# Pool history, gate rows and sample states in a fused decoder layer, and the place of one gate product in each job

## The diff under test

The history tensors get rows of 24 in place of 15, laid out as they are in SBUF, and all four groups have their own place (where the gate buffers TAS were); they are loaded and stored once each. The first gate row has a buffer of its own, A0ROW, and is issued ahead of the pool inputs. The first four merge weights are cast by GpSimd rather than by ScalarE; the next two follow ScalarE's last pool eviction. The last block column of the merge computes its five A products ahead of its five B products, XR[0] lies on the pool output, and its load is issued after those A products, behind the w_out units and ahead of the feed-forward ones. In the jobs the first gate product and its tanh come behind the decay product and the copy of the keys, and the states of a sample job are in two halves, the second behind the output-gate and second gate product.

```diff
@@ -39,11 +39,11 @@
     d_wd = din("wd", [16, 128, 1408])
     d_small = din("small", [128, 64])
     d_consts = din("consts", [128, NCONS])
-    d_spT = din("spT", [128, 4, 16, 15])
+    d_spT = din("spT", [128, 4, 16, 24])
     d_shg = din("shg", [16, 8, 128, 128])
     o_yT = dout("yT", [128, 8, NT])
     o_zpp = dout("zpp", [128, 4, 15])
-    o_zps = dout("zps", [128, 4, 16, 15])
+    o_zps = dout("zps", [128, 4, 16, 24])
     o_nhp = dout("nhp", [8, 128, 128])
     o_nhs = dout("nhs", [16, 8, 128, 128])
     d_x1 = nc.dram_tensor("x1s", [128, 8, NT], F32, kind="Internal").ap()
...
@@ -86,6 +86,7 @@
         SPL = v3(carve(24, BF16), 3)
         wbf_off = apos[0]
         WBF = [carve(2048, BF16) for _ in range(NWB)]
+        tas_off = apos[0]
         TAS = [carve(512, F32) for _ in range(4)]
         STG = [None] * NSTG
         for i in reversed(range(2)):
...
@@ -142,7 +143,9 @@
         ZP = [carve(528, F32) for _ in range(3)]
         PA, PB = [carve(528, F32) for _ in range(2)]
         MT = [carve(512, BF16) for _ in range(4)]
-        ZPS = [v3(carve(16 * 24, F32), 16) for _ in range(2)]
+        ZPSA = carve_at(tas_off, 4 * 16 * 24, F32)
+        ZPS = [v3(ZPSA[:, g * 384:(g + 1) * 384], 16) for g in range(4)]
+        A0ROW = carve_at(mrg_off + 2 * 2 * NT, NT, F32)
         PAS, PBS = [v3(carve(16 * 24, F32), 16) for _ in range(2)]
         T16 = carve(16, F32)
         m_end = apos[0]
...
@@ -150,7 +153,7 @@
         GROW = [carve_at(ut_off + i * 4 * NT, NT, F32) for i in range(4)]
 
         x2_off = mrg_off + 34816
-        XR = [v3(carve_at(yhg_off, 4096, F32), 8), v3(carve_at(yhg_off + 16384, 4096, F32), 8), v3(carve_at(g_off, 4096, F32), 8)]
+        XR = [v3(carve_at(g_off, 4096, F32), 8), v3(carve_at(yhg_off, 4096, F32), 8), v3(carve_at(yhg_off + 16384, 4096, F32), 8)]
         RBQ = [carve_at(x2_off + 12288 + i * 1024, 512, BF16) for i in range(8)]
         TS1 = carve_at(x2_off + 12288 + 8192, 1024, F32)
 
...
@@ -303,10 +306,10 @@
         for it in range(NJ + LAGY + 1):
             if it < NJ:
                 ring("q", it, "qs", it + 1)
+            if it + 1 < NJ:
+                ring("f", it + 1, "th", it + 2)
             if gfill(it, 0) is not None:
                 ring("gt", gfill(it, 0), "gt", gfill(it, 0) + 1)
-            if it + 1 < NJ:
-                ring("f", it + 1, "th", it + 2)
             if it < NJ:
                 ring("g", it, "sg", it + 1)
             if gfill(it, 1) is not None:
...
@@ -332,14 +335,23 @@
 
 
         HQ = [("b", j, ti) for j in range(2) for ti in range(5)] + [("a", j, ti) for j in range(2) for ti in range(5)]
-        HQ += [(ab, j, ti) for j in range(2, 8) for ti in range(5) for ab in "ab"]
+        HQ += [(ab, j, ti) for j in range(2, 7) for ti in range(5) for ab in "ab"] + [(ab, 7, ti) for ab in "ab" for ti in range(5)]
         HX = {key: x for x, key in enumerate(HQ)}
         HBANK = [(0, 1, 2, 7)[x % 4] for x in range(10)] + [x % 8 for x in range(10, 80)]
         for x, (ab, j, ti) in enumerate(HQ):
             freed[UI[("m" + ab, j)]] = ("mg", x + 1)
         NTM = 8
-        tm_free = lambda x: x - 9 if x < 20 else 11 + (x - 20) // 2
+        MADD, tm_free = [], {}
+        for x in range(10, 80):
+            ab, j, ti = HQ[x]
+            if j < 2 or ab == "b":
+                MADD.append(x)
+                tm_free[x] = len(MADD)
+                if j >= 2:
+                    tm_free[HX[("a", j, ti)]] = len(MADD)
         ROWS = [("a", 0), ("a", 1)] + [(ab, j) for j in range(2, 8) for ab in "ab"]
+        GBUF = [A0ROW] + [GROW[(r - 1) % 4] for r in range(1, 14)]
+        GSEM = [("gl4", 16)] + [("gl%d" % ((r - 1) % 4), 16 * ((r - 1) // 4 + 1)) for r in range(1, 14)]
         zb = [("z", q) for q in range(8)] + [("h", 0), ("z", 8), ("z", 9), ("z", 10), ("h", 1), ("z", 11), ("z", 12), ("h", 2), ("z", 13)]
         zb += [("z", 14), ("z", 15), ("h", 3), ("z", 16), ("h", 4), ("z", 17), ("h", 5), ("z", 18), ("z", 19)] + [("h", x) for x in range(6, 10)]
         ZB, ypos = [], {zb.index(("z", min(19, y + 4 + y // 10))): y for y in range(13)}
...
@@ -455,21 +467,24 @@
                     m = e.matmul(PS[3][:, t_], lhsT=KT[i % 2][:, t_], rhs=Q2[i % 2][:, t_], start=True, stop=True)
                 m.then_inc(s["att"], 1)
 
-            def states(i):
+            def states(i, part):
                 h, t = HJ[i]
-                e.wait_ge(s["kc"], i + 1)
-                e.wait_ge(s["vt"], i + 1)
-                if i:
-                    e.wait_ge(s["st"], ST0[i])
-                    if h:
-                        e.wait_ge(s["sa"], 4 * h)
+                if part == 0:
+                    e.wait_ge(s["kc"], i + 1)
+                    e.wait_ge(s["vt"], i + 1)
+                    if i:
+                        e.wait_ge(s["st"], ST0[i])
+                        if h:
+                            e.wait_ge(s["sa"], 4 * h)
                 if t < 4:
+                    if part:
+                        return
                     for c in range(8):
                         e.matmul(PS[5 + c % 2][:, (c // 2) * 128:(c // 2 + 1) * 128], lhsT=KTT[(c % 2) * 64:(c % 2 + 1) * 64, c // 2, :],
                                  rhs=VT[i % 3][(c % 2) * 64:(c % 2 + 1) * 64, c // 2, :], start=True, stop=True).then_inc(s["kv"], 1)
                 else:
                     e.wait_ge(s["vx"], h + 1)
-                    for g in range(4):
+                    for g in (2 * part, 2 * part + 1):
                         if g >= 2:
                             e.wait_ge(s["sa"], 4 * h + g - 1)
                         e.matmul(PS[5 + g % 2][:, :], lhsT=KTT[g * 32:(g + 1) * 32, 0, :], rhs=VX[g * 32:(g + 1) * 32, :, :],
...
@@ -583,20 +598,22 @@
                     c0, n = TILES[t]
                     qf, vo = v3(wslot(UI[("q", h)]), 8), v3(wslot(UI[("v", h)]), 8)
                     mm8(rbank("q", i)[:, :n], qf, 0, UT, c0, n, s["pq"])
-                if gfill(it, 0) is not None:
-                    gate_in(gfill(it, 0))
                 if 0 <= it - 1 < NJ:
                     scores(it - 1)
                 if i + 1 < NJ:
                     decay_in(i + 1)
+                if gfill(it, 0) is not None:
+                    gate_in(gfill(it, 0))
                 if 0 <= it - 1 < NJ:
-                    states(it - 1)
+                    states(it - 1, 0)
                 if i < NJ:
                     bk = rbank("g", i)
                     unit_ready(UI[("v", h)])
                     mm8(bk[:, :n], vo, 128, UT, c0, n, s["pg"])
                 if gfill(it, 1) is not None:
                     gate_in(gfill(it, 1))
+                if 0 <= it - 1 < NJ:
+                    states(it - 1, 1)
                 if 0 <= it - 2 < NJ:
                     outs(it - 2)
                 if i < NJ:
...
@@ -789,12 +806,12 @@
                         if isS[i - 2]:
                             e.wait_ge(s["qx"], HJ[i - 2][0] + 1)
                     e.activation(out=QS[i % 2][:, :n], in_=PS[RI[("q", i)] % NRING][:, :n], func=AF.Silu).then_inc(s["qs"], 1)
-                if gfill(it, 0) is not None:
-                    gate_out(gfill(it, 0))
                 if 0 <= it - 1 < NJ:
                     copy_kt(it - 1)
                 if i + 1 < NJ:
                     decay_f(i + 1)
+                if gfill(it, 0) is not None:
+                    gate_out(gfill(it, 0))
                 if i < NJ:
                     e.wait_ge(s["pg"], i + 1)
                     if i >= 3:
...
@@ -817,9 +834,7 @@
                             e.wait_ge(s["po"], 5 * h)
                         e.activation(out=S0B, in_=S0, func=AF.Copy).then_inc(s["s0b"], 1)
 
-            done[0] = mb0
-            e.wait_ge(s["cast"], mb0)
-            cast_to(mb0)
+            done[0] = UI[("ma", 2)]
 
             def pool_evict(q):
                 g, ti = q // 5, q % 5
...
@@ -838,8 +853,8 @@
                     e.activation(out=ZP[zi % 3][:, 16:16 + n], in_=PS[5 + q % 2][:, :n], func=AF.Copy).then_inc(s["za"], 1)
                 else:
                     e.wait_ge(s["z"], q + 1)
-                    e.wait_ge(s["zsl%d" % (g % 2)], 16 * (g // 2 + 1))
-                    e.activation(out=ZPS[g % 2][:, :, 16:24], in_=s3(PS[5 + q % 2][:, 0:128]), func=AF.Copy).then_inc(s["za"], 1)
+                    e.wait_ge(s["zsl"], 16)
+                    e.activation(out=ZPS[g][:, :, 16:24], in_=s3(PS[5 + q % 2][:, 0:128]), func=AF.Copy).then_inc(s["za"], 1)
 
             def pool_scale(y):
                 g, (c0, n) = y // 5, TILES[y % 5]
...
@@ -850,8 +865,9 @@
             for k, (kind, x) in enumerate(ZB):
                 if kind == "z":
                     pool_evict(x)
-                    if x in (2, 4, 6):
-                        cast_to(mb0 + x // 2)
+                    if x == 19:
+                        e.wait_ge(s["cast"], UI[("ma", 2)])
+                        cast_to(UI[("mb", 2)])
                 elif kind == "y":
                     pool_scale(x)
```

(76 more changed lines are left out.)

## The computation

```python
mod = silu(c) @ w_ada + b_ada
shift1, scale1, gate1, shift2, scale2, gate2 = split(mod)
u = x * (1 + scale1) + shift1
z = u @ w_in       # -> pool | q | f | i | out_gate | gate_A | gate_B
# A: trailing means over windows 2, 4, 8, 16 on four groups of 128 channels
#    (the 15 rows of history come first), minus the token, one 128x128 map
#    per group, one scale per channel; the last 15 rows are an output
# B: per head (8 heads of 128) a recurrence in chunks
f = lb + (1 - lb) * sigmoid(f_in)
S_t = diag(f_t) @ S_{t-1} + (1 - f_t) * i_t^T
o_t = S_t^T @ silu(q_t)         # then RMSNorm per head, times silu(out_gate)
merged = sigmoid(gate_A) * (A @ w_a) + sigmoid(gate_B) * (B @ w_b)
x = LayerNorm(ALPHA * x + gate1 * (merged @ w_out))
h = x * (1 + scale2) + shift2
x = LayerNorm(ALPHA * x + gate2 * ((silu(h @ w_gate) * (h @ w_up)) @ w_down))
```

## Baseline

| what | before |
| --- | --- |
| time, median of 3 runs | 1447.3 us (1445.98 to 1451.41) |
| profiled execution, its own time | 1463.78 us |
| its slowest core, span | 1462.2 us |
| TensorE busy | 1235.3 us (84%) |
| VectorE busy | 727.9 us (50%) |
| ScalarE busy | 553.0 us (38%) |
| GpSimd busy | 230.4 us (16%) |
| DMA | 198.75 MB in 96358 packets, 21600 of them under 512 B |

### Its profile

The page is one execution under the profiler, slowest core; times in us unless marked ns, Lnnn a source line. Parts: engine busy times, 40 slices in busy tenths (PEclk is TensorE's granted clock), DMA queues, the critical chain, the costliest instruction groups (busy, mean ns, idle before and its releaser), DMA issues.

```text
span 1462.2 us, 27154 instructions; the slowest of 8 cores (1434.0 to 1462.2 us)
## 1 busy us (share of the span) xinstructions
PE 1235.3 (84%) x8920; PEld 656.2 (45%) x8920; DVE 727.9 (50%) x1509; ACT 553.0 (38%) x910; POOL 230.4 (16%) x188
## 2 busy tenths in 40 slices
PE   1467989998998989767795986999999999899993
PEld 0234545564655555423342443454444444344453
DVE  0467575686768677558352477532222221133445
ACT  4224344444535445223112654523323232523333
POOL 0014131332233133100452022100000000000000
PEclk9878778899999999979798998899999999999995
DMA  9942536272635536178888433422212112713212
GB/s 275 309 162 75 149 118 186 89 214 87 216 112 162 171 123 207 65 93 21 250 282 271 149 116 115 160 83 105 87 58 87 50 60 92 259 60 116 72 59 73
DMA packets 96358, 198.75 MB, mean 136 GB/s; under 512 B 21600, under 2 KB 46304, under 8 KB 85472
## 3 DMA queue, kind: packets, MB, share of 16 engines
q1 hardware_dynamic: 96224, 197.02, 44.9%
HBM read 151.92 MB, written 45.09 MB: 135 GB/s over the span
## 4 chain that ended last, share of the span: by engine, by line
PE 68%; DMA 11%; DVE 8%; issue 6%; ACT 5%; SPq 1%; DVEq 0%; ACTq 0%
PE PS L425 49%; PE PS L698 9%; PE PS L606 4%; DVE arena L916 3%; DMA arena<-wma 3%; DVE arena L917 2%; DMA arena<-wd 2%; DVE arena L973 2%; DMA arena<-wada 2%; DMA arena<-wo 1%; ACT arena L720 1%; DVE arena L922 1%; DMA arena<-xT 1%; PE PS L519 1%; DMA arena<-win 1%
## 5 line engine op out<-in xcount | busy, mean ns | idle before, releaser
L425 PE MATMUL PS<-arena 128*128 128x512 bf16 (+1 forms) x4320 | 889.0, 365 | 81.7 <-ACT arena L720 24.7
L425 PEld LDWEIGHTS PS<-arena 128*128 128x128 bf16 x4320 | 394.3, 101 | 512.8 <-issue 192.1
L916 DVE TENSOR_TENSOR arena<-arena,PS 128x512 bf16<-128x512 f32 (+3 forms) x230 | 174.5, 764 | 249.5 <-PE PS L425 221.2
L917 DVE SCALAR_TENSOR_TENSOR arena<-PS,arena 128x512 f32<-128x512 f32 (+2 forms) x146 | 98.6, 686 | 224.9 <-PE PS L698 103.1
L917 DVE SCALAR_TENSOR_TENSOR arena<-arena,PS 128x128 f32<-128x128 f32 (+1 forms) x336 | 135.1, 408 | 106.9 <-PE PS L468 40.7
L698 PE MATMUL PS<-arena 128*128 128x512 bf16 (+1 forms) x880 | 178.4, 364 | 1.3 <-DVE arena L916 0.7
L720 ACT ACTIVATE arena<-arena 128x2048 bf16<-128x2048 f32 (+3 forms) x68 | 103.8, 1530 | 127.9 <-DMA arena<-wma 58.9
L884 ACT ACTIVATE arena<-PS 128x512 f32<-128x512 f32 (+1 forms) x110 | 58.4, 532 | 210.4 <-PE PS L425 207.8
L698 PEld LDWEIGHTS PS<-arena 128*128 128x128 bf16 x880 | 81.6, 103 | 83.0 <-issue 10.3
L1321 POOL TENSOR_TENSOR arena<-arena 128x512 bf16<-128x512 bf16 (+1 forms) x40 | 42.7, 1066 | 395.1 <-DVE arena L917 276.8
L869 ACT ACTIVATE arena<-arena 128x512 bf16<-128x512 f32 (+1 forms) x80 | 44.8, 560 | 153.8 <-DVE arena L917 132.6
(11 more groups left out here) (71 smaller groups left out, 815.0 us busy)
## 6 DMA issues: line engine op xcount, KB each, us to landing
arena<-wada SPq DMA_DIRECT2D x24, 1024.0 KB, 8.3
arena<-wgu SPq DMA_DIRECT2D x22, 1024.0 KB, 5.0
arena<-win SPq DMA_DIRECT2D x18, 1024.0 KB, 7.2
arena<-gates SPq DMA_DIRECT2D x16, 1088.0 KB, 10.0
arena<-xT SPq DMA_DIRECT2D x8, 2048.0 KB, 15.1
gates<-arena SPq DMA_DIRECT2D x64, 256.0 KB, 5.9
arena<-wd SPq DMA_DIRECT2D x16, 704.0 KB, 4.6
arena<-wmb SPq DMA_DIRECT2D x16, 512.0 KB, 5.5
```

The costliest lines, as they stand in the source:

```text
L425: i = e.matmul(out, lhsT=wv[:, k, col:col + 128], rhs=act[:, k, c0:c0 + n], start=k == 0, stop=k == kc - 1)
L916: TT = lambda out, in0, in1, op: e.tensor_tensor(out=out, in0=in0, in1=in1, op=op)
L917: STT = lambda out, in0, sc, in1, op0, op1: e.scalar_tensor_tensor(out=out, in0=in0, scalar=sc, in1=in1, op0=op0, op1=op1)
```

## Expected

The prediction took TensorE to bound the kernel, except between the last jobs and the output projection. It took 40 us off there and 12 us in the jobs: 1447.3 - 40 - 12 = 1395 us, range 1374 to 1418.

## Timing with the edit

Run time went down by 5.3%.

The kernel after takes 1371.3 us (median of 4, 1370.39 to 1374.47), the kernel before on the same chip 1447.3 us. The ratio is 0.9473 (95% interval 0.9443 to 0.9503), so about 76 us went.

The account below looks back on a forecast made before the run.

Parts of the forecast that it names:

- I take 12 us of these 27: Jobs: TensorE waits 14.2 us for the transposed keys' copy and 13.0 us for sample states; 12 us of these go.
- The term of pool and merge: Between the last jobs and the output projection: 143 us allowed in place of 183, 40 us gone, all on the path.
- under the last five products: End of the merge: the first xT tile loads while the last five products run; before, xT took 14.8 us there.
- The small pieces: Pool history moves in 60-byte pieces, its store taking 13.6 us; one plain load and store replace them, within the 40 us.
- The way to the slow side: Jobs: scores wait for VectorE about 1.5 us in each of 40 jobs, 60 us against the 40, giving 1467 us; slower 0.02.
- The DMA rows: Between last jobs and output projection: DMA share 0.84 to 1.21 at 15 to 155 GB/s, put down to 60-byte history pieces.

## Afterwards

### Why the prediction was right in direction and too small

**The main cause.** Of the 76 us, 39 come from one edit of which the prediction had only a part of a small term: the states of a sample job in two halves. With that edit alone undone the kernel took 0.9744 of the time before instead of 0.9473. TensorE there ran two state matmuls and then stood still for 2.3 us until VectorE, in the middle of the next job's decay, emptied the bank. At 53 of 56 such waits over the eight cores the clock fell to 1.2 GHz, mostly for 3.4 us. A head took 61.5 us that way and 56.8 us with the second half behind two other products: 2.7 us less idle, and 1.7 us that the clock gave back. All heads together took 570 us instead of 535, which is 35 of the 39.

**The failed step: "I take 12 us of these 27" for the jobs.** The prediction counted 27 us of waits in the jobs (for the copy of the keys and for the sample states) and allowed 12 us of them. It measured 43 us: with both edits of the jobs undone the kernel took 1414.1 us against 1371.3. The step priced waits as part of themselves. It discounted them because VectorE and ScalarE were close behind and the scores would lose their cover; the scores did wait 5.4 us, which is all that this was worth. It left out the granted clock, which fell once in most heads of the kernel before (core 7; us from the start, then busy time of PE, PEld, DVE, ACT and POOL, granted clock, DMA share, GB/s):

```profile
340.00:360.00 20.00, 17.50 (x112) 8.39 (x110) 12.29 (x17) 5.65 (x10) 4.86 (x3) 0.83 0.22 63
...
400.00:420.00 20.00, 16.70 (x141) 9.08 (x139) 13.29 (x21) 7.33 (x15) 7.71 (x4) 0.91 0.17 55
...
460.00:480.00 20.00, 16.91 (x107) 7.67 (x105) 13.67 (x22) 6.50 (x14) 7.71 (x4) 0.83 0.08 28
```

In the kernel after it is 1.00 in each stretch from 140 to 520 us, such as (core 2):

```profile
360.00:380.00 20.00, 19.01 (x187) 11.29 (x188) 16.90 (x29) 9.49 (x19) 8.12 (x5) 1.00 0.26 89
...
420.00:440.00 20.00, 19.32 (x177) 11.09 (x175) 17.53 (x27) 9.53 (x19) 8.52 (x5) 1.00 0.26 93
```

Nor did waits of the same size in total cost the same. With the gate product alone back in its old place, TensorE waited 14.7 us in 14 short waits for the copy of the keys, the clock did not fall in heads 2 to 7, and the kernel took 1376.4 us, 5 us more.

**That the clock follows the stretch around the wait is shown, what exactly it follows is not.** With the states in one piece, nine matmuls of 32 rows put into the wait took 2 us of idle time out of each head and changed neither the 61.5 us nor the lower clock. Nine matmuls of 128 rows in that place, equally long, did away with the lower clock: 60.2 us (that kernel's other edits act behind the jobs). The section on the HAM clock gate in the Trainium skill's "TensorE: Matmul & The Clock Gate" says that the array's clock is low by default and that activity releases it. The trace agrees as far as the clock falls at the wait and rises again in the products behind it; the 32-row fill shows that an engine which the profile calls busy can still lose its clock. And on three of eight cores one wait of 2.4 us was followed by no fall.

**The term of pool and merge: 40 us allowed, 33 measured** (1447 less 1414, with the jobs as before). It came out 7 us too large while the jobs came out 31 us too small, so the two misses offset each other in part. Its size was near, its parts were not. The xT tile put back to its late place cost 9.7 us, close to the 9.8 us that TensorE waited for it in the kernel before. But the load does not run under the last five products, as the prediction had it: it was issued 3.2 us before the last product ended and lies under a wait for a cast and the first two output products. The small pieces, first in the prediction's list, cost 2.5 us alone, 5.5 us with ScalarE's casts in their old order. The first row and two weights loaded late cost nothing alone. A kernel that had pieces, a two-buffer ring, casts and late rows together took 182 us from the last value product to the output projection, 6 more than the kernel after; the kernel before took 208. So some 17 us of the 33 are in none of these parts (6 + 10 = 16 are). What the trace of before has and none of these kernels: SyncE waited 13.2 us for VectorE to clear the history buffers before it issued the history, and with it everything behind, in its order:

```profile
SPq L1453 <- DMA zps<-arena: 33.2, 2, 20.0
SPq L1369 <- ACT arena L720: 26.0, 3, 22.8
SPq L1439 <- DVE arena L1134: 13.2, 1, 13.2
```

(waits of SyncE's queue, 600 to 720 us, kernel before). The change removes that wait too. In the kernel before the first history load was issued 31 us after the last value product (cores 4, 5 and 7), in the kernel with pieces, ring, casts and late rows 19 us (core 4). The first of the late gate rows was issued 83 to 92 us after that product and 73 us after it. TensorE's longest wait for the cast of a merge weight was 9.0 and 5.0 us (core 7 of each). That the wait for the clearing is the missing part fits this, but it was not tried alone and is argued only.

**The way to the slow side did not occur.** The scores, right behind the query product, were to wait 1.5 us in each of 40 jobs, 60 us in all; they waited 5.4 us in seven places.

**The DMA rows were read too directly.** The prediction put a DMA share of 0.84 to 1.21 beside 15 to 155 GB/s; the stretches at 14 and 15 GB/s have shares of 0.48 and 0.63, and the 1.21 stands at 49 GB/s. The page "DMA: Bandwidth & Descriptors" of the Trainium skill, section Specifications, has 512 B as the least transfer for full rate. The trace agrees that the history's pieces of 60 bytes fill the engines for little data (share 1.21 at 49 GB/s). But a share of the engines is no wait of TensorE, and when the pieces were brought back alone, 2.5 us followed.

### What to carry to other kernels

Where TensorE is near its limit, look for the one place in each period where it stands for two or more microseconds with little work around it, and put products there that were due anyway; here a reorder of two matmuls was worth 39 us, more than all changes of pool and merge together (33 us). Price a wait as its length plus half of the time at the lower clock that follows it in the trace, and treat many waits of about one microsecond apart. When a load is to run under other work, look up when the queue that issues it gets there: here it came 3.2 us before that work ended. Before stage times of one profile go into a sum, compare that execution's own time with the median: here 14 us of the jobs were the execution's own.

### What the runs showed of the hardware that was not expected

- The clock fell in a head with one 2.3 us wait among 32-row matmuls and 4.6 us of idle time in all, and did not fall in a head with 3.0 us of idle time in short waits. It did not fall behind each such wait either: with the states in one piece 53 of 56 waits of 2.3 to 2.8 us had a fall, and three of 2.4 us had none.
- Nine matmuls of 32 rows in the wait left 3.4 us in each head at the lower clock, nine equally long ones of 128 rows left none (61.5 and 60.2 us for a head). Each took about 0.23 us (2.11 and 2.12 us for nine).
- The same 120 KB store in 60-byte pieces landed in 20.4 us (median) in the kernel before and in 8.6 us in the kernel after with the pieces put back.
